# Products whose results nobody reads, behind three kinds of step of a two-block transformer kernel

## What was changed

A helper `busy` lets TensorE multiply `ones` by 512 columns of a constant table n times, into one PSUM bank. Nobody reads the results. It is called behind the sums of `Norm` (ten products into bank 4, five where the roots are kept) and of `TwoNorms` (ten), behind the last product of `join` (seven into bank 6), and behind the last column pair of `ffn_up` (ten into bank 6), there after a wait until VectorE has added up all modulations of the stage.

```diff
@@ class Norm
     def pe(self, pe, s):
         if not self.kept:
             wide_sums(pe, self.m, s, self.n)
+        busy(pe, self.m, 4, 5 if self.kept else 10)
@@ class TwoNorms
         wide_sums(pe, self.m, s, T)
         pe.matmul(self.m["ps"][:, 5, :], self.m["ones"], self.plain, start=True, stop=True).then_inc(s["nbc"], 1)
+        busy(pe, self.m, 4, 10)
@@
+def busy(pe, m, bank, n):
+
+    for _ in range(n):
+        pe.matmul(m["ps"][:, bank, :], m["ones"], m["cols"][:, 0:512], start=True, stop=True)
@@ join
                 mm.then_inc(s["mm"], 1)
+            busy(pe, m, 6, 7)
@@ ffn_up
                 if q and u and k == 0 and u <= len(mods.passes):
                     mods.turn(pe, s, u - 1)
+            pe.wait_ge(s["mde"], 2 * len(mods.passes))
+            busy(pe, m, 6, 10)
```

## The computation

```python
a_lat = rms_norm(h_lat, g_norm_mix[i]) * (1 + sc1) + sh1      # a norm with modulation
...                                                           # the mixer
h_lat = h_lat + ga1 * o_lat                                   # o_lat ends in a residual projection
f_lat = rms_norm(h_lat, g_norm_ffn[i]) * (1 + sc2) + sh2
h_lat = h_lat + ga2 * conv_ffn(f_lat, w_ffn_up[i], w_ffn_conv[i], b_ffn_conv[i], w_ffn_down[i])
```

## The kernel as it stood

| | |
|---|---|
| median of 3 runs | 3651.65 us (3648.0 to 3651.66) |
| the profiled execution | 3648.23 us, of which the span from first to last instruction is 3646.4 us |
| TensorE busy | 3324.8 us, 91% of the span |
| VectorE, ScalarE, GpSimd busy | 1436.2, 921.3, 704.0 us |
| mean granted clock of TensorE | 0.958 of 2.4 GHz |

### One profiled run, no edit

One profiled execution on the slowest core, in us unless ns is written; L12 is line 12 of the kernel. 1 busy time (PEld: TensorE's weight loads), 2 busy tenths in 40 slices (PEclk: granted clock), 3 DMA queues, 4 the chain that ended last, 5 costly groups with the idle time before them and its releaser, 6 DMA issues. The chain is left out here.

```text
span 3646.4 us, 67441 instructions
## 1 busy us (share of the span) xinstructions
PE 3324.8 (91%) x27400; PEld 2233.7 (61%) x27400; DVE 1436.2 (39%) x2947; ACT 921.3 (25%) x1739; POOL 704.0 (19%) x683
## 2 busy tenths in 40 slices
PE   6999999999998998999989599979988899999984
PEld 2557555555555687787855389965575465665543
DVE  1113443345322454445356844432255333333324
ACT  2122232222002343222121433334223122222211
POOL 0000322223510023335410000000011233333320
PEclk9999999999999999999999599999999999999997
DMA  5330124312111003532211000001112699999996
GB/s 219 125 111 25 63 97 164 145 52 83 56 38 64 30 12 139 225 135 101 83 55 38 0 4 4 4 23 58 41 37 75 254 364 350 359 362 347 360 389 232
DMA packets 99075, 485.20 MB, mean 133 GB/s; under 512 B 17074, under 2 KB 21202, under 8 KB 55968
## 3 DMA queue, kind: packets, MB, share of 16 engines
q1 hardware_dynamic: 82320, 443.66, 33.2%
q0 software_dynamic: 16528, 38.25, 3.2%
HBM read 466.90 MB, written 31.46 MB: 137 GB/s over the span
## 5 line engine op out<-in xcount | busy, mean ns | idle before, releaser
L993 PE MATMUL psum<-arena 128*128 128x384 f32 (+1 forms) x2464 | 679.1, 436 | 15.7 <-ACT arena L590 10.2
L993 PEld LDWEIGHTS psum<-arena 128*128 128x128 f32 x2464 | 467.2, 191 | 231.9 <-issue 35.6
L825 PE MATMUL psum<-arena 128*128 128x256 f32 (+1 forms) x1904 | 511.5, 430 | 30.9 <-PEq L974 14.9
L825 PEld LDWEIGHTS psum<-arena 128*128 128x128 f32 x1904 | 363.4, 191 | 179.1 <-issue 35.3
L451 POOL TENSOR_TENSOR arena<-arena 128x512 f32<-128x512 f32 x56 | 74.6, 1332 | 1819.3 <-POOLq L2979 889.4
L3510 PE MATMUL psum<-arena 128*64 128x256 f32 x3072 | 352.7, 378 | 15.3 <-DMA arena<-exp_w_in 14.2
L3510 PEld LDWEIGHTS psum<-arena 128*64 128x64 f32 x3072 | 232.4, 134 | 160.4 <-issue 53.0
L1112 DVE SCALAR_TENSOR_TENSOR arena<-arena 128x511 f32<-128x511 f32 (+1 forms) x264 | 176.9, 712 | 138.4 <-ACT arena L1090 135.3
L1064 ACT ACTIVATE arena<-psum 128x384 f32<-128x384 f32 (+1 forms) x176 | 76.8, 437 | 522.6 <-PE psum L993 522.2
L3524 PE MATMUL psum<-arena 128*64 128x512 f32 x768 | 185.3, 601 | 0.7 <-DMA arena<-exp_w_in 0.7
L1106 DVE TENSOR_TENSOR arena<-psum,arena 128x384 f32<-128x384 f32 (+1 forms) x132 | 64.7, 490 | 292.8 <-PE psum L993 292.7
(11 more groups left out here) (525 smaller groups left out, 5106.3 us busy)
## 6 DMA issues: line engine op xcount, KB each, us to landing
arena<-exp_w_in SPq DMA_DIRECT2D x207, 1024.0 KB, 11.9
arena<-w_mod_r_in SPq DMA_DIRECT2D x72, 1024.0 KB, 7.3
arena<-w_ffn_up_in SPq DMA_DIRECT2D x44, 1024.0 KB, 4.8
arena<-w_ffn_down_in SPq DMA_DIRECT2D x32, 704.0 KB, 4.1
arena<-w_in_in SPq DMA_DIRECT2D x35, 512.0 KB, 3.5
arena<-yrows SPq DMA_DIRECT2D x8, 2048.0 KB, 15.9
arena<-w_even_in_in SPq DMA_DIRECT2D x17, 512.0 KB, 3.5
arena<-w_qkv_in SPq DMA_DIRECT2D x12, 512.0 KB, 3.5
```

The lines of the kernel that those rows point to most:

```text
L825: mm = pe.matmul(pair_bank(ps, q, x, h), lhsT[:, k, :], rhs[:, k, :], start=(k == 0 and x in (1, 2, 7)), stop=(k == KH - 1), skip_group_ch ...
L993: return pe.matmul(pair_bank(ps, q, x, h), feed.weights(m, q, x)[:, k, :], b.moving(x)[:, k, :], start=(k == 0 and x in (1, 2, 7)), stop=( ...
```

## Timing with the edit

About level: a run takes 0.45% more time than it did.

The changed kernel takes 3667.86 us in the median, against 3651.65 before: 1.0045 times as long, with a 95% interval of 1.0032 to 1.0058. It is slower by 16 us; 3668 was predicted. One of its six executions took 4049.37 us, with a mean granted clock of 0.854 where the others had 0.97, and the ratio leaves it out; the other five lie between 3666.96 and 3672.31.

The account below looks back on a forecast made before the run. TensorE was taken to bound the kernel, running almost without a break inside stages. Fill delays less clock give-backs at nine places summed to +20.1 us on the profiled 3648.23, giving 3668.3; predicted 3668, range 3656 to 3679.

Parts of the forecast that it names:

- The price: One added f32 product of 512 columns takes 0.86 us at the upper clock, 1.72 at the lower.
- The barrier: At a residual projection the barrier was assumed to wait for TensorE's fill to end, with no row showing it.
- Its length behind TensorE: The next stage begins 1.3 us after the last engine has ended, with 0.9 to 1.6 allowed.
- The added wait for the modulations: At the end of the up projections, TensorE's wait for VectorE's sums of the modulations was priced at 0.
- The third product: First down projection: the third of a column pair's seven products needs GpSimd's sums, 1.3 us late; +0.7 us there.
- The sum over places: Delays less clock give-backs at nine filled places, from +0.4 to +4.8 us each, +20.1 us in all.
- `hgrn_in`: Norm with kept roots, five fill products: TensorE 4.3 us late, 2.7 given back; +1.6 us (1.0 to 2.2).
- The router: Behind w_out and norm_only: about 3 us idle ahead of it; +0.8 us if the clock holds, +3.0 if not; +2.3 taken.
- One reading: TensorE's largest waits inside the stages are few; those that come back are at stage borders.
- That the barrier doesn't wait: Rival: other engines start on time and only TensorE's own order delays the sums; +10 us, 3658, chance 0.12.
- That the change is faster because the fill lies in the waits: Rival: the clock never falls at stage borders; about -9.5 us, 3639, at 0.6 us a product; chance 0.09.
- the break-even of 0.68 us a product: Price of a fill product that decides between slower (0.86 us, +20) and faster (0.6 us, -9.5).

Follow-up runs that it names:

- the run with fourteen products: Against the kernel before: fill only behind the five residual projections, fourteen products of 512 columns each in place of seven; a single execution took 3691.38 us.
- the fitted run: Against the kernel before: fill products of 256 columns, their number cut at each place to end just inside its measured wait; 3631.45 us against 3652.96, ratio 0.994.
- joins only: Against the kernel before: only the fill behind the five residual projections; with seven products each 3659.0 us against 3649.61, ratio 1.0023.
- norms only: Against the kernel before: only the fill behind the norms' sums, ten products, five in hgrn_in; 3658.39 us against 3649.61, ratio 1.0023.

## Looking back

### Why the prediction was right

**The price** of a product, 0.86 us, held: the fill's passes at the upper clock last as long as those of the sums did.

```profile
L656 PE MATMUL psum<-arena x240: 590/592/1193, 45.9 to 2812.4; 128*128 128x512 f32 x120
```

240 instructions are the 120 products, 590 ns at the upper clock with the tail, 1193 at the lower. Seven took 451.49 to 457.49 without the tail. The price of 0.216 us in the Trainium skill, TensorE: Matmul & The Clock Gate, section Back-to-back issue gap, doesn't hold for these f32 products.

**The barrier** was the main step assumed without a row. The trace after and the run with fourteen products show it: ScalarE, TensorE and GpSimd begin only behind the fill's end. Its length behind TensorE, taken as 1.3 us, was 0.97 in the first place and 6.3 in the five together, 1.3 in the mean. The sums began 3.3, 3.3, 4.1, 2.3 and 4.1 us later, where the sum had 3.6, 3.3, 4.1, 2.3 and 3.8. The added wait for the modulations, priced at nothing, cost nothing: the fill follows the last product without a gap.

**The third product** at the up projections went as reasoned: in the first down projection TensorE had gained 0.7 us (0.6 reasoned) before it, waited 0.6 there for GpSimd's weight sum, and was 0.5 late some products on.

**The sum over places** was +20.1, measured 18.8 in the traces; seven of nine terms are within 0.3 us. Two were mis-sized. `hgrn_in`: the fill was granted 0.67 of the clock over its 6.46 us, where 6.76 were reckoned with, so the clock rose earlier than the 5.0 us assumed; TensorE was 3.9 us late in place of 4.3, which makes +1.2 in place of +1.6. The 3.8 to 6.2 us in which the clock was seen to rise leave out the shortest row, 3.09. The router: I took the clock to fall in the idle time behind the fill; it was 2.46 us (2803.34 to 2815.48 less 9.68), and the clock was 1.00 through it and behind; +1.3, near the lower bound of 0.8.

**That the medians** agree to 0.2 us is luck: the effect came out 3.9 us too large (20.1 against 16.2) and was added to an execution 3.4 below the median, and the two cancel. The mechanism doesn't rest on that; the places do.

**One reading** was too narrow: waits that come back aren't at stage borders alone. TensorE's table before also has eight waits for weights by DMA at the modulations (21.1 us) and 24 for VectorE inside the scan behind `rwkv_in` (12.6 us). The change doesn't touch them.

**The rivals.** That the barrier doesn't wait has fallen. That the change is faster because the fill lies in the waits was wrong for this fill and right for the mechanism: with products of half the length it is 14 us faster, on the other side of the break-even of 0.68 us a product that the prediction named. The rule of the Trainium skill, TensorE: Matmul & The Clock Gate, section Why this matters for your kernels, to leave no long idle stretches between bursts, agrees with the fitted run (ratio 0.994). The whole change (1.0045) shows the other side: fill that outlasts its wait can cost more than the clock gives back.

### What to carry to other kernels

In this kernel fill paid while the part that sticks out of its wait cost less than half of the slow time that it saved: that half comes back once, and what sticks out delayed every engine behind the next barrier in full. Best was fill that ended just inside the wait. Count the price of a fill product from a row of the same form and type, cut its number to each wait on its own, and where a stage starts with work of another engine that TensorE needs (the weight sums in the second down projection), expect nothing from fill: fitted, it gained 0.0 there. A table of waits can't judge such a change, since fill makes the waits vanish either way.

### What was not expected

The clock behind one and the same short wait held in some executions and fell in others, with the same real products around it: the 2.45 us inside the second up projection, before and in the run with half-length products:

```profile
1421.41:1424.80 3.39, 3.39 (x16) 2.98 (x17) 2.92 (x5) 2.18 (x3) 0.00 (x0) 1.00 0.49 205
```

```profile
1413.55:1416.90 3.35, 3.35 (x9) 2.70 (x10) 2.92 (x5) 1.89 (x3) 0.00 (x0) 0.59 0.52 215
```

In the ten traces without fill in that wait it fell in four (joins only with seven and with fourteen products, norms only, half length), and cost 1.7 us each time. There are several such waits (2.43 us at the border between Fourier and scan, worth 1.5 in the trace after; 3.09 in the first up projection). What decides it was not tried; that the fill ahead of these waits has a part in it isn't ruled out. It is enough to hide effects of two or three us in any comparison of single executions of this kernel.
